# Where the key and value cache is copied: fewer copies beside the first weights, more beside the last projection

**Trace summary.** How to read it: one execution, slowest core, us unless ns; L and a number is a source line. 1 busy time by engine, 2 the same in 40 slices (tenths; PEclk the granted TensorE clock), 3 DMA queues, 4 the chain that set the end, 5 groups by cost and what they waited for, 6 DMA issues and landing times.

```text
span 2493.9 us, 24960 instructions
## 1 busy us (share of the span) xinstructions
PE 1745.1 (70%) x9462; PEld 1431.5 (57%) x9462; DVE 1752.7 (70%) x2410; ACT 882.3 (35%) x1385; POOL 1134.3 (45%) x484
## 2 busy tenths in 40 slices
PE   7998899899969613000130222899999999999798
PEld 5875778787859601000130222677777777777676
DVE  1066232422146999999999999889998989997714
ACT  3223122223223201000380794744444444444332
POOL 3663233335626456888767885122222122221154
PEclk9998899899989856555555555999999999999899
DMA  9997999997998769999999997399999999998547
GB/s 346 394 388 264 372 422 405 369 386 268 371 359 341 282 269 391 423 422 422 421 406 382 422 422 329 150 373 389 400 386 365 341 363 381 378 382 307 210 185 261
DMA packets 131558, 881.86 MB, mean 354 GB/s; under 512 B 18962, under 2 KB 20562, under 8 KB 55540
## 3 DMA queue, kind: packets, MB, share of 16 engines
q1 hardware_dynamic: 76148, 477.65, 49.8%
q0 software_dynamic: 55296, 402.68, 40.0%
HBM read 871.28 MB, written 141.63 MB: 406 GB/s over the span
## 4 chain that ended last, share of the span: by engine, by line
issue 27%; PE 22%; DVE 20%; POOL 19%; DMA 8%; ACT 2%; POOLq 0%; SPq 0%; ACTq 0%; DVEq 0%
POOL expert_rows L554 12%; DVE expert_rows L1267 8%; PE psum L1450 7%; POOL w_lo L536 7%; DMA v_raw<-in_peer_v 7%; PE psum L1452 6%; PE psum L1451 6%; DVE v_lo L1392 2%; DMA expert_rows<-in_peer_u,experts 2%; DVE expert_rows L1327 1%; DVE x_tokens L1336 1%; ACT v_hi L837 1%; DVE chunk_one_hot L1213 1%; PE psum L1729 1%; PE psum L1465 1%
## 5 line engine op out<-in xcount | busy, mean ns | idle before, releaser
L1267 DVE SCALAR_TENSOR_TENSOR expert_rows<-expert_rows,x_tokens 128x2048 f32<-128x2048 f32 x256 | 577.8, 2289 | 25.3 <-DMA expert_rows<-in_peer_u,experts 24.3
L554 POOL DMA_INDIRECT expert_rows<-in_peer_u,experts x256 | 515.2, 2012 | 172.4 <-DVE expert_rows L1267 94.8
L536 POOL TENSOR_TENSOR w_lo<-w_raw,w_hi 128x2048 fp32r<-128x2048 f32 x80 | 372.1, 4651 | 466.7 <-ACT w_hi L585 466.7
L1450 PE MATMUL psum<-v_hi,gate_matrix_hi 128*128 128x512 f32 x1024 | 406.0, 397 | 30.2 <-DVE v_lo L1392 29.9
L837 ACT ACTIVATE v_hi<-v_raw 128x1024 fp32r<-128x1024 f32 x256 | 271.5, 1061 | 396.7 <-DMA v_raw<-in_peer_v 307.8
L1451 PE MATMUL psum<-v_lo,gate_matrix_hi 128*128 128x512 f32 x1024 | 400.1, 391 | 0.0
L1452 PE MATMUL psum<-v_hi,gate_matrix_lo 128*128 128x512 f32 x1024 | 400.1, 391 | 0.0
L1392 DVE TENSOR_TENSOR v_lo<-v_raw,v_hi 128x1024 fp32r<-128x1024 f32 x256 | 309.9, 1220 | 73.6 <-ACT v_hi L837 72.2
L585 ACT ACTIVATE w_hi<-w_raw 128x2048 fp32r<-128x2048 f32 x80 | 153.2, 1915 | 374.3 <-PE psum L1452 282.9
L1450 PEld LDWEIGHTS psum<-v_hi,gate_matrix_hi 128*128 128x128 f32 x1024 | 192.7, 188 | 92.9 <-issue 34.0
L1729 PE MATMUL psum<-one_hot_first_gated,one_hot_second 128*128 128x128 f32 x320 | 74.2, 407 | 214.8 <-ACT one_hot_first_gated L767 209.9
(11 more groups left out here) (315 smaller groups left out, 3068.9 us busy)
## 6 DMA issues: line engine op xcount, KB each, us to landing
v_raw<-in_peer_v SPq DMA_DIRECT2D x256, 512.0 KB, 7.0
out<-in_state_attn_k SPq DMA_DIRECT2D x64, 1020.0 KB, 10.8
out<-in_state_attn_v SPq DMA_DIRECT2D x64, 1020.0 KB, 10.9
w_raw<-in_w_in SPq DMA_DIRECT2D x48, 1024.0 KB, 8.2
cache_part<-in_k_parts SPq DMA_DIRECT2D x40, 1024.0 KB, 10.2
cache_part<-in_v_parts SPq DMA_DIRECT2D x40, 1024.0 KB, 12.5
w_raw<-in_w_out SPq DMA_DIRECT2D x16, 1024.0 KB, 7.0
w_raw<-in_peer_wq SPq DMA_DIRECT2D x16, 1024.0 KB, 7.4
```

The source lines that it names most:

```text
L536: nc.gpsimd.tensor_tensor(l_, r_, h_.bitcast(f32), ALU.subtract).then_inc(w_lo_ready, 1)
L554: pool.indirect_dma_start(ring[slot_of(n)][:, :], None, u_tab, bass.IndirectOffsetOnAxis(idx_p[:, n // PAIRS, n % PAIRS:n % PAIRS + 1], 0) ...
L1267: V.scalar_tensor_tensor(out=g, in0=g, scalar=1.0, in1=xt[:, t, :], op0=ALU.mult, op1=ALU.mult, accum_out=hdot[:, t, j:j + 1]).then_inc(u_ ...
L1450: MM(out, lh, rh, start=start, stop=False)
```

**Timings so far.**

- time, median of 3 (lowest to highest): 2502.22 us (2499.08 to 2503.23)
- the profiled execution: its time, its span: 2495.72 us, 2493.9 us
- TensorE busy: 1745.1 us, 70%
- VectorE busy: 1752.7 us, 70%
- GpSimd busy: 1134.3 us, 45%
- ScalarE busy: 882.3 us, 35%
- bytes moved by transfers: 881.86 MB, mean 354 GB/s

**Reference program.**

```python
h = jnp.einsum('btd,de->bte', x, w_in)                    # 2048 -> 6144
...                                                       # attention, short convolution, w_out, layer norm
h = layer_norm(DEEPNORM_ALPHA * h + peer_ffn(h, peer_wq, peer_subkeys, peer_u, peer_v), ln2_g, ln2_b)
gate = jax.nn.sigmoid(jnp.einsum('btd,de->bte', h, ple_gate))   # 2048 -> 2048
return h + gate * jnp.einsum('btp,pd->btd', p_i, ple_proj)
...
k_all = jnp.concatenate([state_attn_k[i].astype(k.dtype), k], axis=1)   # (8, 2048 + 8, 8, 128)
v_all = jnp.concatenate([state_attn_v[i].astype(v.dtype), v], axis=1)
...
ksl.append(k_all[:, n_all - keep_s:])                     # the last 2048 positions
vsl.append(v_all[:, n_all - keep_s:])
```

**Change tried.** The number of copies behind each load differs in two places. Beside pieces 2 to 23 there are 22 copies, one behind each. In the last projection there are two behind each load of the first three quarters and one behind the first load of the last quarter, 21 in all, and 9 are left for the call behind the last load. The total is 128 as before; all other copies stand where they stood.

```diff
             copies(3)
             for pc in range(2, 24):
                 load_w(pc)
-                copies((2, 2, 2, 1)[pc % 4])
+                copies((1, 1, 1, 1)[pc % 4])
             load_w(24)
             load_w(25)
...
             for c in range(4):
-                load_chunk(w_gate, c, 80 + c * PPC, 2 if c == 0 else 0, (2, 2, 1, 1) if c == 0 else (1, 1, 0, 0), W_GATE)
+                load_chunk(w_gate, c, 80 + c * PPC, 2 if c == 0 else 0, (2, 2, 2, 2) if c < 3 else (1, 0, 0, 0), W_GATE)
             copies(16 * NB - copied[0])
```

**Forecast.** It took TensorE to set the pace at the start and in the last projection, with copies draining behind the last load; 3 us won at the start and 4.5 us lost at the end gave about 1.5 us net, 2504 us, range 2497 to 2511.

**Outcome.** The edit hardly moved the run time (+0.34%).

The changed kernel takes 2509.97 us (median of 9 runs, 2497.7 to 2514.56), the kernel before 2499.08 us in the same comparison (2492.98 to 2503.23). The ratio is 1.0034, 95% interval 1.0019 to 1.005: slower by 8.5 us, at least 4.7 and at most 12.5. The profiled execution took 2510.84 us with a span of 2509.0 us.

A forecast was written before the change was run, and what follows sets the result against it.

The forecast's parts named there:

- the start gives little back: First projection: 44 us of transfer time leave the first 200 us, little on the path as TensorE is busy; gain about 3 us.
- the prediction's price: Cache copies: one of 1.04 MB at 382 GB/s takes 2.7 us of all transfer engines.
- 1 to 2 us of its 3 us from 40 to 60 us: Start: one copy fewer lands the fourth piece 2.7 us earlier, of which TensorE can use 1 to 2 us.
- loads land late behind two copies: Last projection: six pieces with two copies each take 8.2 us, 0.9 us over the pace, 5 us in all.
- the two-slot ring: Last projection's weight pieces: the ring hides about half of the 5 us that six late loads cost.
- the price of the drain behind the last load: End: nine copies take 25 us, 2 MB of results 5 us; drained near 2497 us where the span ended at 2493.9.
- slip and drain overlap: End: late loads and the drain behind the last load overlap; loss put at 4 to 5 us.
- no change as the likeliest case: Whole kernel: net about 1.5 us, no change within 0.2%; chance 0.50.
- a case that had been given 0.35: Whole kernel: slower by over 0.2%; chance 0.35.
- the strongest way to slower: Ring hides nothing: 5 us of slip and 3 us of drain add to 8 us, start returns nothing; 2510 us.

**Why the prediction missed the slowdown.**

**The main cause.** The kernel became slower because the copies moved to the end lie on the path that sets the end. With 16 copies more at the end, as in the change, and the start untouched, the kernel took 10.8 us more than before (5.0 to 16.3); with 16 copies fewer at the start and the end untouched it took 5.5 us less (11.8 less to 1.0 more). From the first load of the last projection to the end the changed kernel needs 174.5 us where the kernel before needed 163.5 us: 11.0 us lost, 3.4 us won at the start, 7.6 us net by the traces, within the measured 8.5 us (4.7 to 12.5).

**Right: the start gives little back.** The prediction said about 3 us, since TensorE was already busy there. The first value load, where the expert stage begins, starts 3.4 us earlier; over all profiles it starts at 1228.7 to 1230.3 us with fewer copies at the start (four) and at 1232.5 and 1233.0 us without (two). So 16 copies fewer, 44 us of transfer time by the prediction's price, returned no more than that. TensorE was busy 39 to 39.6 of each 40 us before, and idle time of transfers beside a full TensorE bought nothing here. The prediction expected 1 to 2 us of its 3 us from 40 to 60 us; TensorE's busy time there did not change (17.72 and 17.68 us), so that the sum came out right is partly luck. The gain came later: between 115 and 212 us ScalarE waited four times for a weight load before the change (23.7 us) and never after it, and the lead of the changed kernel's loads grew from 0.5 us at 116 us to 3.3 us at 182 us.

**Right in mechanism: loads land late behind two copies.** The prediction put a load behind two copies at 8.2 us against a pace of 7.3 us and let the two-slot ring of weight pieces hide half of the 5 us that six of them cost. Three of the six kept the pace, the other three took 7.9, 8.8 and 8.2 us, and the loads' median landing rose from 4.8 to 7.6 us. The last load slips 3.0 us, where the prediction let some 2.5 us through, and the last store 4.2 us. The Trainium skill, page "DMA: Bandwidth & Descriptors", section "Queues, rings and completion order", states that each transfer engine consumes the descriptors of a ring in order; the trace agrees as far as it goes, for with two copies ahead of them loads took up to 10.4 us to land, where 6.8 us was the most before.

**Wrong: the price of the drain behind the last load.** This is the term that was most mis-sized: 3 us in the prediction, 7.9 us in the traces (40.0 us from the last load's issue to the end, where it was 32.1 us). The prediction charged the copies behind the last load 2.7 us each, from 382 GB/s, and had the queues empty near 2497 us, 3 us after the end before. That rate belongs to a stretch in which copies run between loads. Behind the last load copies go almost alone, and from 2480 to 2500 us the changed kernel moves 314 GB/s at a share of 0.98. With 22 copies behind the last load in place of 9, and no late load, each copy more cost 3.3 us. The last load's 1.05 MB, nine copies of 1.04 MB and 2.6 MB of results are 13.1 MB; in 40.0 us that is 327 GB/s, where the price used gave 34 us. The row that showed the right price lay in the trace before the change: its six trailing copies and the results behind them moved 313 GB/s from 2470 to 2480 us.

```profile
2470.00:2480.00 10.00, 10.00 (x46) 8.27 (x45) 0.00 (x0) 1.59 (x1) 4.61 (x1) 1.00 0.94 313
```

**Wrong: slip and drain overlap.** The prediction let late loads and drain cover each other, 4 to 5 us together instead of some 5.5. They add up: the drain starts at the last load's issue, so the 3.0 us by which that slips move the whole drain, and 40.0 us follow where 32.1 us followed before, when TensorE and the last sums set the end. 3.0 + 7.9 = 10.9 us. No run had nine copies behind the last load and no late load; an estimate from the run with 22, whose end came 82.8 us after its last load, takes off 13 copies of 1.04 MB at the 317 GB/s of its trace and leaves 40 us, so the slip shortens the drain by nothing. Without the nine trailing copies the end comes 167.6 us after the first load in place of 174.5, so they cost 6.9 us and the late loads the other 4.1.

The forecast was 1.5 us more than before, with no change as the likeliest case; 8.5 us were measured, a case that had been given 0.35. The measured 2509.97 us lies in the range of 2497 to 2511, close to its upper end. That it also lies beside the 2510 us named as the strongest way to slower, nothing hidden and nothing overlapped, is partly luck: that sum had the right form at the end, but put 8 us there, where 11.0 us were lost, and nothing at the start, where 3.4 us were won.

**Open.** The expert stage differs by 7.6 us between the two profiles compared. In the four profiles with fewer copies at the start it took 1101.3 to 1107.2 us, in the two with the start untouched 1097.8 and 1103.7 us. These overlap, and single runs of the kernel before differ by up to 22.7 us, so the profiles neither tie it to the change nor clear the change of it. The runs with only the start changed bound what it could cost there to about 5 us (1.0 + 3.9), and no run bounds it more closely. Why copies almost alone move slower than copies between loads, no run shows.

**What to carry to other kernels.**

Background transfers behind the last load that the program waits for are no filler: once the compute left after that load takes less time than the bytes queued, each further copy counts in full (here 3.3 us). So compare bytes queued at the last load, over the rate seen there, with the compute left; here 32 us were left. The six copies of before fitted, since their kernel ended 3.4 us after its last store, as it did with none behind the last load; nine did not. Price a transfer by a row in which the same mix runs, and where a slipped issue starts a drain, add the two.

**What the runs showed of the hardware that was not expected.**

Copies from device memory to device memory almost alone moved 313 to 317 GB/s at shares of 0.94 to 0.98, while the mix of copies and weight loads in the last projection moved 381 GB/s at a share of 0.98. So a share near 1 does not tell the rate. A result store also held SyncE for 25.81 us when 22 copies had been queued before it, and another one 6.76 us behind nine, against 0.48 us for the last store before the change: a long queue can stop the engine that issues, not only delay what stands in it.
